# Conv tap scaling on VectorE, and a reordered head and tail of the last stage, in an eight-core decoder-layer kernel

## What was changed

Two parts. In the convolution the product with the last tap, `acc = cu * w2`, is made by VectorE with a `tensor_scalar`, ahead of the two tap additions and in the batch that holds projection 0, in place of ScalarE's activation; ScalarE's instruction and the waits on it are gone. In the last stage the sum `total(2)` moves from GpSimd to VectorE, ahead of the loop; GpSimd makes the root of tile 0 before it waits for and halves `wpp`; and in the steps s = 16 and 17 the squares, roots and final products of tiles 13 and 14 come after the gate work of the step, on ScalarE, VectorE and GpSimd.

```diff
-                ones('all', j, 4, nacc, (POOL if j < 3 else DVE).at('ss', j, 4))
+                ones('all', j, 4, nacc, (POOL if j < 2 else DVE).at('ss', j, 4))
...
-                    elif name[3] == 2:
-                        _, c, tb, jj = name
-                        act.wait_ge(*DVE.at('cu', c * NB + tb))
-                        if c + tb > 0:
-                            act.wait_ge(*DVE.at('y_n', c * NB + tb - 1))
-                        act.activation(out=acc[:, 0:n], in_=cu[:, 2:2 + n], func=AF.Copy, scale=cwcol[:, c, 2:3]).then_inc(*ACT.up('acc', c * NB + tb))
...
-                    act.wait_ge(*(POOL if j < 3 else DVE).at('sqfree', j, fo - 2))
+                    act.wait_ge(*(POOL if j < 2 else DVE).at('sqfree', j, fo - 2))
...
             for s in range(NR + 3):                       # ScalarE
-                if s >= 3:
+                if 3 <= s < NR + 1:
                     square_rows(3, s - 3)
...
                     gate(512, 'gr', s - 2, 1)
+                if s >= NR + 1:
+                    square_rows(3, s - 3)
...
-                        if m > 0:
-                            dve.wait_ge(*ACT.at('acc', m - 1))
...
-                        dve.wait_ge(*ACT.at('acc', m))
+                        dve.wait_ge(*DVE.at('cu', m))
+                        step(dve.tensor_scalar(out=acc[:, 0:n], in0=cu[:, 2:2 + n], scalar1=cwcol[:, c, 2:3], scalar2=None, op0=ALU.mult))
...
             downs(7, 4)                                   # VectorE
+            total(2)
             for s in range(NR + 3):
                 if s < NR:
                     resid_rows(2, s, 'dr', 7)
-                if s >= 3:
+                if 3 <= s < NR + 1:
                     final_rows(s - 3)
...
+                if s >= NR + 1:
+                    final_rows(s - 3)
...
                 if s == 5:
-                    total3()
+                    total(3)
...
             pool.dma_start(out=wpp.rearrange("p k n -> p (k n)"), in_=w_pp).then_inc(*k['wpp'].up('w'))
+            rs_rows(2, 0)
             pool.wait_ge(*k['wpp'].at('w'))
             pool.tensor_scalar(out=wpp, in0=wpp, scalar1=0.5, scalar2=None, op0=ALU.mult).then_inc(*POOL.up('wpp'))
-            total(2)
...
             for s in range(NR + 3):                       # GpSimd
-                if s >= 3:
+                if 3 <= s < NR + 1:
                     rs_rows(3, s - 3)
-                if s < NR:
+                if 0 < s < NR:
                     rs_rows(2, s)
...
+                if s >= NR + 1:
+                    rs_rows(3, s - 3)
```

More of the change, by code:

```diff
@@ L814, in square4 @@
                 if fo >= 2:
-                    act.wait_ge(*(POOL if j < 3 else DVE).at('sqfree', j, fo - 2))
+                    act.wait_ge(*(POOL if j < 2 else DVE).at('sqfree', j, fo - 2))
                 elif j > 1:
-                    act.wait_ge(*POOL.at('sqfree', j - 1, fo + 6))
+                    act.wait_ge(*(POOL if j < 3 else DVE).at('sqfree', j - 1, fo + 6))
                 act.wait_ge(*(DVE.at('x', j, 4, fo) if j < 3 else POOL.at('x', 3, 4, fo)))
@@ L1241, in gated_ple, with total @@
                 DVE.table['dve', ('u', i)] = DVE.n
-            def total3():
+            def total(j):
                 for fo in range(1, 8):
-                    dve.wait_ge(*ACT.at('sq', 3, 4, fo))
+                    dve.wait_ge(*ACT.at('sq', j, 4, fo))
                     if fo == 1:
-                        dve.wait_ge(*PE.at('ones', 2, 4))
-                        dve.tensor_tensor(out=nacc, in0=sqb[0], in1=sqb[1], op=ALU.add).then_inc(*DVE.up('ss', 3, 4))
-                        DVE.table['dve', ('sqfree', 3, 0)] = DVE.n
+                        dve.wait_ge(*PE.at('ones', j - 1, 4))
+                        dve.tensor_tensor(out=nacc, in0=sqb[0], in1=sqb[1], op=ALU.add).then_inc(*DVE.up('ss', j, 4))
+                        DVE.table['dve', ('sqfree', j, 0)] = DVE.n
                     else:
                         dve.wait_ge(*DVE.now())
-                        dve.tensor_tensor(out=nacc, in0=nacc, in1=sqb[fo % 2], op=ALU.add).then_inc(*DVE.up('ss', 3, 4))
-                    DVE.table['dve', ('sqfree', 3, fo)] = DVE.n
+                        dve.tensor_tensor(out=nacc, in0=nacc, in1=sqb[fo % 2], op=ALU.add).then_inc(*DVE.up('ss', j, 4))
+                    DVE.table['dve', ('sqfree', j, fo)] = DVE.n
             def final_rows(t):
```

## The computation

```
cu   = gc * u                                  # conv group, 512 channels
yc   = conv_w[0]*full[:, 0:S] + conv_w[1]*full[:, 1:1+S] + conv_w[2]*full[:, 2:2+S]
yc   = gb * yc                                 # full = two earlier rows, then cu
x   += concat(mLSTM, yc) @ w_out
x   += relu(rmsnorm(x) @ w_up)**2 @ w_down
gate = sigmoid(rmsnorm(x) @ w_ple_gate)
x   += gate * (p @ w_ple_proj)                 # the last stage
y    = rmsnorm(x)
```

## The kernel as it stood

| | us |
|---|---|
| median of 3 runs, slowest core | 961.94 (961.85 to 962.33) |
| profiled execution, its own time | 963.96 |
| its span on core 0, the slowest | 962.3 |
| spans of the 8 cores | 946.9 to 962.3 |
| TensorE busy | 843.0 (88%) |
| VectorE busy | 567.1 (59%) |
| ScalarE busy | 325.0 (34%) |
| GpSimd busy | 228.4 (24%) |

### Profiler output for the unedited kernel

How to read it: one execution, slowest core, us unless ns; L and a number is a source line. 1 busy time by engine, 2 the same in 40 slices (tenths; PEclk the granted TensorE clock), 3 DMA queues, 4 the chain that set the end, 5 groups by cost and what they waited for, 6 DMA issues and landing times.

```text
span 962.3 us, 16106 instructions; the slowest of 8 cores (946.9 to 962.3 us)
## 1 busy us (share of the span) xinstructions
PE 843.0 (88%) x5000; PEld 439.6 (46%) x5081; DVE 567.1 (59%) x980; ACT 325.0 (34%) x707; POOL 228.4 (24%) x274
## 2 busy tenths in 40 slices
PE   0697999877776889999899999999999995999993
PEld 0343445543443444545454545445454553454441
DVE  3464234667767567675556657556665632656763
ACT  2433136533424356522111211112121131456552
POOL 1000028744443121211020200202000004355563
PEclk9889999998999999999999999999999998899997
DMA  7750144416154571131241330515036041011211
GB/s 184 189 146 17 33 82 106 114 45 165 46 131 111 144 178 45 45 87 46 44 88 44 77 100 22 111 44 133 22 68 130 1 89 44 22 46 66 81 69 73
DMA packets 18867, 79.15 MB, mean 82 GB/s; under 512 B 2770, under 2 KB 3538, under 8 KB 14562
## 3 DMA queue, kind: packets, MB, share of 16 engines
q0 software_dynamic: 4464, 29.91, 17.0%
q1 hardware_dynamic: 14322, 48.21, 15.3%
HBM read 94.97 MB, written 13.08 MB: 112 GB/s over the span
## 4 chain that ended last, share of the span: by engine, by line
PE 72%; DVE 11%; issue 6%; DMA 5%; ACT 3%; POOL 2%; DVEq 1%; ACTq 0%; POOLq 0%; SPq 0%
PE psum L334 69%; DVE arena L933 2%; DMA arena<-w_in 2%; DMA arena<-xT 1%; DMA arena<-sC 1%; PE psum L531 1%; DVE arena L1029 1%; DVE arena L1030 1%; ACT arena L767 1%; DMA arena<-w_pp 1%; DVE arena L1142 1%; DVE arena L1024 1%; ACT arena L830 1%; DVE arena L1047 1%; DVE arena L1239 0%
## 5 line engine op out<-in xcount | busy, mean ns | idle before, releaser
L334 PE MATMUL psum<-arena 128*128 128x512 bf16 (+4 forms) x4347 | 808.0, 343 | 58.0 <-DVE arena L933 19.1
L334 PEld LDWEIGHTS psum<-arena 128*128 128x128 bf16 (+1 forms) x4428 | 398.2, 100 | 436.6 <-issue 86.2
L855 ACT ACTIVATE arena<-psum 128x512 f32<-128x512 f32 (+2 forms) x160 | 82.0, 515 | 297.0 <-PE psum L334 283.7
L1130 DVE TENSOR_TENSOR arena<-arena,psum 128x512 f32<-128x512 f32 x240 | 160.1, 684 | 36.9 <-PE psum L334 36.8
L1167 DVE TENSOR_TENSOR arena<-arena,psum 128x512 bf16<-128x512 f32 (+2 forms) x160 | 92.3, 583 | 132.5 <-ACT arena L855 130.6
L1377 POOL DMA_DIRECT2D arena<-w_down x8 | 4.4, 546 | 284.1 <-DVE arena L1122 153.0
L830 ACT ACTIVATE arena<-arena 128x1024 bf16<-128x1024 f32 x45 | 47.3, 1051 | 56.9 <-POOL arena L1447 48.1
L1142 DVE SCALAR_TENSOR_TENSOR arena<-arena 128x1024 bf16<-128x1024 f32 x30 | 40.7, 1356 | 19.6 <-POOL arena L1396 15.5
L1447 POOL TENSOR_TENSOR arena<-arena 128x512 f32<-128x512 f32 (+1 forms) x38 | 47.1, 1261 | 15.4 <-DVE arena L1239 15.3
L933 DVE SCALAR_TENSOR_TENSOR arena<-arena 128x512 bf16<-128x512 f32 (+3 forms) x64 | 31.9, 569 | 24.4 <-ACT arena L659 24.4
L841 ACT ACTIVATE arena<-psum 128x1024 bf16<-128x1024 bf16 x30 | 30.4, 1016 | 32.5 <-PE psum L531 32.5
(11 more groups left out here) (190 smaller groups left out, 571.2 us busy)
## 6 DMA issues: line engine op xcount, KB each, us to landing
arena<-w_up POOLq DMA_DIRECT2D x8, 1024.0 KB, 10.2
arena<-w_down POOLq DMA_DIRECT2D x8, 1024.0 KB, 9.1
arena<-sC SPq DMA_DIRECT2D x16, 512.0 KB, 4.1
yT<-arena SPq DMA_DIRECT2D x15, 512.0 KB, 2.6
arena<-xT SPq DMA_DIRECT2D x6, 1024.0 KB, 7.8
arena<-xR SPq DMA_DIRECT2D x3, 2048.0 KB, 9.3
arena<-gscr SPq DMA_DIRECT2D x16, 256.0 KB, 3.4
sCo<-arena SPq DMA_DIRECT2D x8, 512.0 KB, 2.7
```

The costliest lines, as they stand in the source:

```text
L334: inst = pe.matmul(out, l, r, start=(i == 0), stop=(i == len(pairs) - 1))
L855: act.activation(out=rtmp[i % 2][:, 0:n], in_=Pf(banks.of('up', fb, fc, tb))[:, 0:n], func=AF.Relu).then_inc(*ACT.up('relu', i))
L1130: dve.tensor_tensor(out=xr(t)[:, hs], in0=xr(t)[:, hs], in1=Pf(banks.of(*key, t, half)), op=ALU.add).then_inc(*DVE.up('out', *key, t, half))
```

## A guess before measuring

The chunk stage was taken as a TensorE-VectorE ring, the last stage as filled by TensorE. Chunk stage +2.0, head -3.6, tail -3.2 sum to -4.8 us: 961.94 - 4.8 = 957.1 us, stated range 951.5 to 960.5.

## Timing with the edit

New time over old: 0.9929, so faster.

| | before | after |
|---|---|---|
| median of 11 runs each, us | 963.59 | 957.72 |
| ratio, 95% interval | | 0.9929 [0.9912, 0.9946] |
| span of the profiled execution, us | 962.3 (core 0) | 956.0 (core 1) |
| its own time, us | 963.96 | 957.66 |
| busy, us: TensorE / VectorE / ScalarE / GpSimd | 843.0 / 567.1 / 325.0 / 228.4 | 846.3 / 583.3 / 313.3 / 225.1 |

The changed kernel is faster by 0.7% (0.5 to 0.9%), some 6.8 us. The median of 957.72 lies 0.6 us from the forecast 957.1. A part of that closeness is luck: the kernel before ran at 963.59 in this comparison, 1.65 us above the 961.94 that the forecast started from, and the gain was larger than the forecast 4.8 too, by 1.1 us in the medians and 2.0 in the ratio.

The account below looks back on a forecast made before the run.

Parts of the forecast that it names:

- The scaling itself: Convolution, VectorE's new tensor_scalar: 0.48 us at 512 elements, 0.41 at 384, 0.29 at 144; other bound 0.75 at 512.
- The meetings: Chunk stage: VectorE's scaling and a GpSimd instruction exclude each other; in piece 3 some 0.35 us in three of four cases.
- Pieces 0 and 1: First two pieces of each channel group in the chunk stage: scaling is new VectorE work, +1.8 and +2.3 us over four.
- my upper bound: Chunk stage: +5 us, at 0.75 us a scaling with longer stops that bring TensorE's lower clock more often.
- Pieces 2 to 4: Later pieces of each channel group: VectorE's waits for ScalarE fall from 9.3 to 7.9 us, a gain of 1.4.
- Chunk stage: Stage from 178 to 336 us: 1.8 + 2.3 - 1.4 - 0.7 (counter waits) = +2.0 us; bounds -1.9 and +5.
- The head: Start of last stage: tile 0's root comes earlier, but GpSimd's weight halving holds the first normalisation; gain 3.6 us.
- The first rival: Head of last stage: L1142 not held by L1438, gain 8.1 instead of 3.6 us, 952.6 down to 950.6; chance 0.14.
- The other rivals: Scaling meets nobody, 953.2, chance 0.12; head gives nothing, 960.7, 0.07; chunk stage pays in all 20 pieces, 970.8, 0.04.
- The signs: New trace: chunk stage 2 us longer on every core, first L1142 some 6.3 us, TensorE's head stop 7, tail 3.4 less.
- TensorE's stops in B: Part of the chunk stage: the forecast would be wrong if these stops shrank.
- The tail: End of last stage: tile 14's tanh goes ahead of tile 13's square; gain 3.2 us, bounds 2.5 and 4.2.

## Review

### Why the prediction was right, and where it was not

The time and the sign were right, and so was the make-up: two gains at the ends against a loss in the middle. The sizes within it were right less often than the total. Step by step:

- **The scaling itself**: right, 0.49 us at 512 against 0.48 forecast, 0.29 at 144 against 0.29. Its mean at 512 was forecast at 0.48 to 0.7 and is 0.86. The meetings were counted right: 1.28 in piece 1, 0.48 in piece 2 and three of four cases longer by 0.35 in piece 3 are the prediction's own working, and their mean is 0.83, so the forecast of the mean did not follow from it. Piece 3's meetings cost 0.43 each, and its interval grew by 0.20 where the sum had a gain.
- **Pieces 0 and 1**: VectorE's delay was right. From L1086's start to L1025's it is 196.52 - 192.80 = 3.72 us, forecast 3.69. In the slow kind of piece 1's intervals it is 11.92 against 11.47 before, +0.45 for the forecast 0.57; in the quick kind of piece 0's, 6.48 against 6.00. What these delays come to was wrong for both. The clock that falls behind the longer stop of piece 1 was only in my upper bound, and it belonged in the sum: it takes the mean of piece 1 to +0.95, 3.8 us over four, for the forecast 2.3. Piece 0 was charged too much: its slow kind (up to 7.61 before, up to 7.54 after) has no delay at all, and its mean rose by 0.08, 0.3 us over four, for the forecast 1.8; in the run of the scaling alone it rose by 0.28, 1.1 us.
- **Pieces 2 to 4**: forecast -1.4 - 0.7 = -2.1, measured 4 x (-0.41 + 0.20) - 3 x 0.09 = -1.1 us.
- **Chunk stage**: +2.0 forecast, +2.9 timed alone, +2.8 in the mean over the cores of the two profiled executions. It comes near because its terms missed to both sides: piece 1 by +1.5, pieces 2 to 4 by +1.0, piece 0 by -1.5. That each core would lose 2 us was wrong: the longest stage grew by 1 and those of the quick cores by some 5.
- **The head**: the step that missed is that L1438 holds L1142 until 0.2 us before its end. Everything ahead of it came as forecast: L824 starts 5.11 after the last L1117 ends (forecast 4.79, so 0.3 late), the root ends 2.23 later (2.22), L1437 starts at once, VectorE 0.18 behind it. But L1137 ends 6.96 after L824's start, not 8.65. So -3.6 became -3.6 - 1.7 + 0.3 = -5.0, and the traces have -4.96 for the pair of slowest cores. That the run alone has -5.2 confirms it less than it seems: core 0, from which the sum was made, had the longest head of all, as its `wpp` came late. In the mean of the cores that run gained 4.0 up to the first transpose and 1.2 behind it, the second of which the sum did not have. The rule was drawn from one instruction of 1.90 us. It does hold for L1346, which let L1023 go 0.2 before its end (195.54 - 0.49 = 195.05; L1346 ends at 195.26). The Trainium skill (SBUF — State Buffer, "Who interferes with whom") says that whichever of the two engines issues first gets the shared ports for the whole instruction. For the `tensor_scalar` on bf16 that is not what these traces show: VectorE got going 3.46 us into 5.38, and 0.41 into 1.51.
- **The first rival**, L1142 not held, was priced at 8.1 for the head. It did not happen, but the kernel with the halving on ScalarE made it happen: 814.19 - 804.95 = 9.24 us from the last L1117 to the transpose, 8.2 less than the 17.48 before.
- **The other rivals**: the scaling does meet GpSimd (1.29 against 0.49 us), the head does give its gain, and the stage does not pay in all pieces: piece 2 is 0.41 us shorter.
- **The signs**: TensorE's stop at the head was forecast at 7 us and is 5.72, and the first L1137 at 6.3 and is 4.56, both by the step that missed at the head. TensorE's stops in B did not shrink: the longest grew from 3.1 to 3.6.
- **The tail**: -3.2, measured -3.20 in the traces of the changed kernel and of the tail alone, -2.4 (1.1 to 3.7) by the time alone. The held small operation on GpSimd is there. The last product comes 3.20 earlier for the forecast 3.4, and the transfers, for which 0.2 of that was taken off, cost nothing. From the last transpose, where the forecast put it, the tail is 3.2 less with the tail alone and 4.1 after, of which 0.6 is there with the head alone too.

The sum of terms as measured alone, +2.9 - 5.2 - 2.4 = -4.7, is the forecast's -4.8 although its three terms were off by +0.9, -1.6 and +0.8 us. That they cancel is luck, and only the parts run alone could show it.

### What to carry to other kernels

Time each part of a combined change alone: here one of three parts cost 3 us, and the kernel without it came out 2.2 us below the change as made. Where work is added ahead of a stop of TensorE's behind which some cores of the profile already show the lower clock, price the fall on the others too, and look at all cores: the slowest one shows it least. Before a long GpSimd instruction on weights or constants is placed next to VectorE work on the path, see whether ScalarE stands idle there: moving this one was worth 2.8 us. And where a stretch ends in a wait for a load, read it on every core before taking one core's length as the gain: here it was 15.2 to 17.5 us long.

### What the runs showed of the hardware

- VectorE's two-input instruction, behind GpSimd's `tensor_scalar` on bf16, got going 3.46 us into its 5.38 (2048 columns) and 0.41 into its 1.51 (512 columns), if it took its usual 1.28 from there; GpSimd's bf16 `tensor_tensor` of 1.17 us (L1346) held for all but 0.2. What sets the share I did not find.
- Four 512-wide halvings cost 1.49 us each on GpSimd, the 2048-wide one 5.38, though another bf16 `tensor_scalar` of 128x512 there (L1330) takes 0.73. ScalarE made the 2048-wide one in 1.89.
- The same stop of 3.09 us was followed by full clock on one core and by 0.53 of it on another, in one execution of one program; with the scaling of piece 1 on VectorE, where these stops lasted 3.15 to 3.8 us, 3 of 160 intervals came out quick, against 14 to 21 of 32 in the five executions with all scaling on ScalarE.
- A VectorE `tensor_scalar` of 128x512 in fp32 takes 0.49 us with nobody in its way, and 0.91 to 1.33 behind a GpSimd instruction.
